# Modulation vectors of an adaLN block: from VectorE multiply-adds to fp32 matmuls in four column groups

## What was changed

The modulation chunks are no longer read by VectorE. TensorE multiplies each row block (moving, 128 x 512, plain float32) by its column of `csilu`, broadcast to 32 columns (stationary); row block k of a chunk goes to output partitions 32k to 32k+31 of one PSUM bank, and the two chunks of a block accumulate there. ScalarE copies the bank to a single `acc`, and TensorE sums it as before, with a column `quads` that picks one row of each group of 32 in place of the ones. Matmuls and copy of a block come at the end of a step, its sum at the end of the next step. A modulation chunk's buffer is released by TensorE (`ada_used`). In the dense layer the two chunks of a block now come behind the first two of six weight chunks, in four of the rounds.

```diff
-BEHIND_DENSE = [0] * 4 + [0, 1, 0] * 8
+BEHIND_DENSE = [0] * 4 + [1, 1, 0, 0, 0, 0] * 4
+QUAD = P // CK
+class Due:
+    def after(self, first, last):
+        done = ada_blocks(first, last)
+        for n in done:
+            if self.open is not None:
+                yield "sum", self.open
+            self.open = n
+            yield "pair", n
+        if not done and self.open is not None:
+            yield "sum", self.open
+            self.open = None
...
 (SyncE)
+                if g - RAW in b.adas:
+                    sp.wait_ge(ada_used, b.adas.index(g - RAW) + 1)
+                elif g >= RAW or b.raw.loops:
+                    sp.wait_ge(raw_done, b.raw.done(g - RAW, 2) - 2 * sum(n < g - RAW for n in b.adas))
...
 (TensorE)
-            def ada_sum(*which):
-                pe.wait_ge(raw_done, b.raw.done(b.raw.n - 1, 2))
+            def ada_pair(n):
+                pt = take_O()
+                for c, g in enumerate(b.adas[2 * n:2 * n + 2]):
+                    pe.wait_ge(landed[b.raw.slot(g)], (b.raw.before(g) + 1) * 16)
+                    for k in range(CK):
+                        at = c * CK + k
+                        ins = mm(pt[k * QUAD:(k + 1) * QUAD, :], csilu[:, at:at + 1].broadcast_to([P, QUAD]),
+                                 raw[b.raw.slot(g)][:, k * W:(k + 1) * W], c == 0, c == 1)
+                    ins.then_inc(ada_used, 1)
+                partials[0] = b.O.n - 1
+
+            def ada_sum():
+                pe.wait_ge(O_free[b.O.slot(partials[0])], b.O.before(partials[0]) + 1)
                 pt = take_T()
-                for i, n in enumerate(which):
-                    for k in range(4):
-                        ins = mm(pt[:, 4 * i + k:4 * i + k + 1], acc[ada_buffer(n)][:, k * P:(k + 1) * P], ones[:, 0:1])
+                for k in range(4):
+                    ins = mm(pt[:, k:k + 1], acc[:, k * P:(k + 1) * P], quads[:, 0:1])
                 ins.then_inc(T_full, 1)
...
             for j in range(FIRST):
-                ada_sum(j)
+                ada_pair(j)
+                ada_sum()
...
 (TensorE, dense layer)
                         gate_up(pA[0:2], G, g_free, 2, CK, W)
+                        ada_ended(at)
                         turn_a(CK)
                         gate_up(pA[2:4], U, u_free, 2, CK, W)
                         down(CK)
-                        ada_ended(at)
...
 (ScalarE)
+            def ada_copy(n):
+                act.wait_ge(ada_used, 2 * n + 2)
+                v = b.O.take()
+                copy(acc[:, :], pO[b.O.slot(v)][:, :]).then_inc(O_free[b.O.slot(v)], 1)
...
 (VectorE)
-            def ada_chunk():
-                for k in range(CK):
-                    src, sc = s[:, k * W:(k + 1) * W], csilu[:, c * CK + k:c * CK + k + 1]
-                    if c + k == 0:
-                        ins = V.tensor_scalar(dst[:, :], src, sc, None, ALU.mult)
-                    else:
-                        ins = V.scalar_tensor_tensor(dst[:, :], src, sc, dst[:, :], ALU.mult, ALU.add)
+            V.tensor_reduce(quads[:, :], ident.rearrange("p (k n) -> p k n", k=CK)[:, :, 0], AX_X, ALU.add).then_inc(quads_ready, 1)
```

More of the change, by code:

```diff
@@ L165, in __init__ @@
     def __init__(self):
-        self.raw, self.ada = Turn(RAW), Turn()
+        self.raw, self.adas = Turn(RAW), []
         self.hl, self.hl_in = Turn(HL), Turn(HL)
@@ L208 @@
 assert 2 * FIRST + sum(BEHIND.values()) == 2 * DEPTH * ADA
-def ada_buffer(n):
-    return n % 4
+QUAD = P // CK
 def ada_blocks(first, last):
@@ L219, in ada_blocks, with __init__ @@
     return range(count(first), count(last))
+class Due:
+    def __init__(self):
+        self.open = None
[8 more added lines that the diff above has]
+            yield "sum", self.open
+            self.open = None
 S_COUNT = {"cmp": 1, "sel": 2, "win": 2, "ret": 1, "fox": 2}
@@ L270, in build @@
         tmp = sb("tmp", [P, W])
-        acc = [sb(f"acc{i}", [P, W], at=(here[0] + 31) // 32 * 32 + 2048 * i) for i in range(4)]
+        quads = sb("quads", [P, 1])
+        acc = sb("acc", [P, W], at=(here[0] + 31) // 32 * 32)
         oT_hi[0] = sb("oTn_hi", [P, 4, SEQ], F32R)
@@ L374, in build @@
         csilu_ready = sem("csilu_ready")
+        ada_used = sem("ada_used")
+        quads_ready = sem("quads_ready")
         dve_link = sem("dve_link")
@@ L429, in _, with load, block8 @@
             b = Books()
-            def load(src, kb=CK):
+            def load(src, kb=CK, ada=False):
                 g = b.raw.take()
                 slot = raw[b.raw.slot(g)]
-                if g >= RAW or b.raw.loops:
-                    sp.wait_ge(raw_done, b.raw.done(g - RAW, 2))
+                if g - RAW in b.adas:
+                    sp.wait_ge(ada_used, b.adas.index(g - RAW) + 1)
+                elif g >= RAW or b.raw.loops:
+                    sp.wait_ge(raw_done, b.raw.done(g - RAW, 2) - 2 * sum(n < g - RAW for n in b.adas))
+                if ada:
+                    b.adas.append(g)
                 sp.dma_start(slot[:, :].rearrange("p (k n) -> p k n", k=kb), src).then_inc(landed[b.raw.slot(g)], 16)
-            def block8(w, c0):
+            def block8(w, c0, ada=False):
                 for k in range(KB // CK):
-                    load(chunk_rows(w, k * CK * P, c0))
+                    load(chunk_rows(w, k * CK * P, c0), ada=ada)
             sp.dma_start(tab[:, :], table).then_inc(tab_in, 16)
@@ L457, in mixed @@
                     for _ in range(BEHIND.get(b.hl.n, 0)):
-                        load(ada_chunk(n))
+                        load(ada_chunk(n), ada=True)
                         n += 1
@@ L472, in _ @@
             for j in range(FIRST - 1):
-                block8(a["ada_w"][0], j * W)
+                block8(a["ada_w"][0], j * W, True)
             for l in range(DEPTH):
@@ L478, in _ @@
             sp.dma_start(routw[:, :, :], a["router_w"][0].rearrange("(k p) e -> p k e", p=P)).then_inc(small_in, 16)
-            block8(a["ada_w"][0], (FIRST - 1) * W)
+            block8(a["ada_w"][0], (FIRST - 1) * W, True)
             n_ada = 2 * FIRST
@@ L577, in half_in @@
                 h = b.hl.take()
-                g = b.raw.take() if i == 0 else b.raw.n - 1
-                pe.wait_ge(raw_done, b.raw.done(g, 2) - (1 - i))
+                if i == 0:
+                    b.raw.take()
+                pe.wait_ge(raw_done, b.hl.done(h))
                 for _ in range(i * BEHIND.get(h // 2, 0)):
-                    b.raw.take()
+                    b.adas.append(b.raw.take())
                 return w_hi[b.hl.slot(h)], w_lo[b.hl.slot(h)]
@@ L630, in gate_row @@
                     ins.then_inc(A_full, 1)
+            due = Due()
             def ada_ended(first):
-                for n in ada_blocks(first, b.hl.n // 2):
-                    ada_sum(n)
+                for what, n in due.after(first, b.hl.n // 2):
+                    if what == "pair":
+                        ada_pair(n)
+                    else:
+                        ada_sum()
             def head(c0, h, t, w=HD):
@@ L648, in _ @@
                 turned([rows[l][0:ROWS, :]], P)
-            def ada_sum(*which):
-                pe.wait_ge(raw_done, b.raw.done(b.raw.n - 1, 2))
+            partials = [0]
+            def ada_pair(n):
[10 more added lines that the diff above has]
+                pe.wait_ge(O_free[b.O.slot(partials[0])], b.O.before(partials[0]) + 1)
                 pt = take_T()
-                for i, n in enumerate(which):
-                    for k in range(4):
-                        ins = mm(pt[:, 4 * i + k:4 * i + k + 1], acc[ada_buffer(n)][:, k * P:(k + 1) * P], ones[:, 0:1])
+                for k in range(4):
+                    ins = mm(pt[:, k:k + 1], acc[:, k * P:(k + 1) * P], quads[:, 0:1])
                 ins.then_inc(T_full, 1)
+            pe.wait_ge(csilu_ready, 1)
+            pe.wait_ge(quads_ready, 1)
             for j in range(FIRST):
                 for _ in range(2):
-                    b.raw.take()
-                ada_sum(j)
+                    b.adas.append(b.raw.take())
+                ada_pair(j)
+                ada_sum()
             def attention_scores(c, l):
@@ L883, in _ @@
                         down(CK)
-                        ada_ended(at)
+                    at = b.hl.n // 2
                     gate_up(pA[0:2], G, g_free, 1, KB, W // 2)
+                    ada_ended(at)
                     turn_a(CK)
@@ L1077, in _, with ada_ended @@
             nc.scalar.activation(csilu[:, :], cols[:, 0, R_C:R_C + 8], ACT.Silu).then_inc(csilu_ready, 1)
-            skip(b.T, DEPTH + FIRST)
-            skip(b.raw, 2 * FIRST)
+            skip(b.T, DEPTH)
+            def ada_copy(n):
+                act.wait_ge(ada_used, 2 * n + 2)
+                v = b.O.take()
+                copy(acc[:, :], pO[b.O.slot(v)][:, :]).then_inc(O_free[b.O.slot(v)], 1)
+            skip(b.raw, 2 * FIRST)
+            due = Due()
+            def ada_ended(first):
```

(47 more changed lines are left out.)

## The computation

```python
for l in range(DEPTH):                        # DEPTH = 2, x is 256 x 1024
    mod = silu(c) @ ada_w[l] + ada_b[l]       # c: 1 x 1024, ada_w[l]: 1024 x 6144
    sh1, sc1, g1, sh2, sc2, g2 = split(mod, 6)
    h = rms_norm(x, norm_mix[l]) * (1 + sc1) + sh1
    x = x + g1 * token_mixing(h, w_in[l], ...)     # w_in: 1024 x 7456, three mixers
    h = rms_norm(x, norm_ffn[l]) * (1 + sc2) + sh2
    f = swiglu(h, ...) if l % 2 == 0 else moe_ffn(h, ...)
    x = x + g2 * f
return rms_norm(x, final_norm)
```

## Baseline

| | |
|---|---|
| time, median of 3 (us) | 2280.14 (2279.96 to 2285.78) |
| profiled execution: time / span (us) | 2284.24 / 2282.4 |
| TensorE (PE) busy | 2029.5 us, 89% |
| VectorE (DVE) busy | 1670.7 us, 73% |
| ScalarE (ACT) busy | 1239.4 us, 54% |
| DMA | 534.54 MB, 234 GB/s in the mean |
| chain that ended last | PE 77%, DVE 14%, ACT 5% |

### One profiled run, no edit

One profiled execution on the slowest core, in us unless ns is written; L12 is line 12 of the kernel. 1 busy time (PEld: TensorE's weight loads), 2 busy tenths in 40 slices (PEclk: granted clock), 3 DMA queues, 4 the chain that ended last, 5 costly groups with the idle time before them and its releaser, 6 DMA issues.

```text
span 2282.4 us, 27552 instructions
## 1 busy us (share of the span) xinstructions
PE 2029.5 (89%) x9132; PEld 1634.3 (72%) x9140; DVE 1670.7 (73%) x2026; ACT 1239.4 (54%) x1572; POOL 85.1 (4%) x133
## 2 busy tenths in 40 slices
PE   2878879989997789889969999999999999999996
PEld 2767767767775677667758778687877868778685
DVE  6786354566666975355569888887988979889787
ACT  1434334434332433344337777676877767687684
POOL 0410000000000600000000000000000000000000
PEclk9988679989997878689979999999999999999998
DMA  8674113446662764015429989797997979899793
GB/s 304 234 277 169 38 56 129 148 131 224 235 203 92 246 233 148 19 61 164 164 89 365 320 314 364 264 368 269 359 357 272 366 263 368 313 328 360 268 366 120
DMA packets 275179, 534.54 MB, mean 234 GB/s; under 512 B 10720, under 2 KB 21168, under 8 KB 274992
## 3 DMA queue, kind: packets, MB, share of 16 engines
q1 hardware_dynamic: 275120, 533.74, 66.9%
HBM read 532.66 MB, written 1.05 MB: 234 GB/s over the span
## 4 chain that ended last, share of the span: by engine, by line
PE 77%; DVE 14%; ACT 5%; issue 2%; DVEq 2%; DMA 0%; SPq 0%; ACTq 0%
PE pA L568 16%; PE pA L569 16%; PE pA L570 16%; PE pO L568 6%; PE pO L569 6%; PE pO L570 6%; PE pT L615 4%; DVE w_lo L1339 4%; DVE acc L1355 4%; PE pA L573 3%; PE pT L573 3%; PE pO L573 2%; ACT S L1128 1%; ACT PT L1026 1%; ACT w_hi L1026 1%
## 5 line engine op out<-in xcount | busy, mean ns | idle before, releaser
L1339 DVE TENSOR_TENSOR w_lo<-raw,w_hi 128x1024 fp32r<-128x1024 f32 x914 | 1096.1, 1229 | 327.0 <-ACT w_hi L1026 309.0
L1026 ACT ACTIVATE w_hi<-raw 128x1024 fp32r<-128x1024 f32 x914 | 959.1, 1062 | 520.6 <-PE pA L570 394.6
L568 PE MATMUL pA<-w_hi,x_lo 128*128 128x512 f32 x896 | 360.2, 402 | 1.7 <-DVE x_lo L1808 0.8
L569 PE MATMUL pA<-w_lo,x_hi 128*128 128x512 f32 x896 | 354.2, 395 | 0.0
L570 PE MATMUL pA<-w_hi,x_hi 128*128 128x512 f32 x896 | 354.2, 395 | 0.0
L568 PE MATMUL pA<-w_hi,h_lo 128*128 128x512 f32 (+1 forms) x736 | 302.6, 411 | 30.9 <-DVE w_lo L1339 30.9
L569 PE MATMUL pA<-w_lo,h_hi 128*128 128x512 f32 (+1 forms) x736 | 297.2, 404 | 0.0
L570 PE MATMUL pA<-w_hi,h_hi 128*128 128x512 f32 (+1 forms) x736 | 296.6, 403 | 0.0
L568 PE MATMUL pO<-w_hi,aT_lo 128*128 128x512 f32 x536 | 218.5, 408 | 19.3 <-DVE yacc L1717 8.8
L569 PE MATMUL pO<-w_lo,aT_hi 128*128 128x512 f32 x536 | 216.8, 404 | 0.0
L570 PE MATMUL pO<-w_hi,aT_hi 128*128 128x512 f32 x536 | 216.5, 404 | 0.0
(11 more groups left out here) (226 smaller groups left out, 1827.1 us busy)
## 6 DMA issues: line engine op xcount, KB each, us to landing
raw<-in_moe_w SPq DMA_DIRECT2D x336, 1024.0 KB, 6.5
raw<-in_w_in SPq DMA_DIRECT2D x60, 1024.0 KB, 5.1
raw<-in_ada_w SPq DMA_DIRECT2D x48, 1024.0 KB, 5.3
raw<-in_ffn_w SPq DMA_DIRECT2D x33, 1024.0 KB, 5.2
raw<-in_w_out SPq DMA_DIRECT2D x8, 1024.0 KB, 5.0
raw<-in_cmp_k_w SPq DMA_DIRECT2D x4, 1024.0 KB, 5.5
raw<-in_cmp_v_w SPq DMA_DIRECT2D x4, 1024.0 KB, 5.7
raw<-in_w_read_nsa SPq DMA_DIRECT2D x4, 1024.0 KB, 5.1
```

Source lines behind the costliest of these rows:

```text
L568: nc.tensor.matmul(dst, xl, wh, start=first, stop=False, skip_group_check=True)
L569: nc.tensor.matmul(dst, xh, wl, start=False, stop=False, skip_group_check=True)
L1026: return nc.scalar.activation(dst, src, ACT.Copy)
L1339: V.tensor_tensor(w_lo[m][:, :], raw[s][:, i * HALF:(i + 1) * HALF], w_hi[m][:, :].bitcast(F32), ALU.subtract).then_inc(raw_done, 1)
```

## A guess before measuring

It took VectorE and TensorE to share the limit where the change acts. Gains of 3 us at the start and 8 us per mixing, with the dense layer paying 9 and regaining 5, gave about -15 us: 2264 us, range 2238 to 2310.

## On the chip

The kernel now needs 2.0% more time.

The changed kernel takes 2326.93 us (2324.36 to 2331.02, four runs) against 2280.86 us in the same comparison: ratio 1.0199, 95% interval 1.0185 to 1.0212, some 45 us slower. The profiled execution took 2324.59 us, its span is 2322.8 us.

A forecast was written before the change was run, and what follows sets the result against it.

The forecast's parts named there:

- adds no DMA bytes: Whole kernel: the change adds 192 plain fp32 matmuls and 24 ScalarE copies, but nothing to the loads.
- The price of the matmuls: Added modulation matmuls: about 0.9 us for one of 512 columns by itself, 2 to 2.5 us for a group of eight.
- four column groups run side by side: Modulation matmuls on TensorE: output column groups mostly overlap, so eight take 2 to 2.5 us, not 7.3; no row shows it.
- The strongest way it saw to the other side: Column groups run one after another: 58 us more per mixing, 29 us in the dense layer, about 2375 us; slower 0.22.
- The gain of the relieved VectorE: 3 us won at the start; each mixing wins most of TensorE's idle 24 or 19 us in its front part.
- Partly in idle time of the attention steps: Each mixing pays eight matmul groups, 16 to 20 us, some of it while TensorE idles there; net gain 8 us each.
- The dense layer: Pays four matmul groups, 9 us, and gets back some 5 us of waits for w_lo.

## Looking back

### Why the prediction was wrong

The prediction was 2264 us, some 15 us faster, in 2238 to 2310 us. Measured were 2326.93 us, 45 us slower.

- **What it left out: how long a modulation chunk keeps its load buffer.** It counted that the change adds no DMA bytes, and had no term for when the buffers come free. VectorE had read a modulation chunk right behind the weight chunk ahead of it; TensorE reads it at the end of the step. In the compression step, eight chunks for six buffers, the queue of loads stood still for 19.7 and 16.7 us until the modulation matmuls came (before, no wait there was over 4.9 us), the DMA share fell from 0.93 to 0.63, and the stretch from the fourth to the fifth projection block grew from 38 to 56 us in both layers: 35.6 of the 40 us by which the two profiled executions differ. That is the main cause. With the same matmuls done right behind each weight chunk (early release), the stretch took 39.7 and 39.3 us and the kernel 2298.15 us (1.0065 times before, in place of 1.0199). With the late release put into the old kernel alone it became 0.85% slower.
- **The price of the matmuls was right at full clock, and in part by luck.** It took 0.9 us for one of them from a row of sixteen that took 5.46 us, and 2 to 2.5 us for a group of eight on the guess that four column groups run side by side. The row's sixteen records are eight matmuls, for each plain fp32 matmul leaves two records (the added 192 leave 384). Read as sixteen, they give half the price. They also ran at a granted clock of 0.50 (1.2 GHz), the third figure from the end of this row of the old trace, which gives twice the price at full clock:

```profile
283.40:289.00 5.60, 5.51 (x17) 4.56 (x18) 1.40 (x3) 0.00 (x0) 0.00 (x0) 0.50 0.00 0
```

  The two errors cancel: four matmuls of 512 columns took 4.03 us, some 1.0 us each, at a granted clock of 1.00. A group of eight took 1.92 us there and 3.64 us at 0.50, so the guess of four side by side held. The strongest way it saw to the other side, groups one after another at 2375 us, did not happen: the kernel got slower by a cause it did not name.
- **The gain of the relieved VectorE was partly right.** It gave 3 us at the start and, in each mixing, most of TensorE's idle 24 and 19 us in the front part. Measured: 4 us at the start, 7 and 8 us in the first four blocks, and nothing in the compression stretch even with early release (38 to 39.5 us). That stretch held 12.3 and 11.3 us of the idle time. There the loads are nearly as tight as VectorE was, 0.93 before and 0.90 with early release, so TensorE's idle time was not VectorE's alone to give back.
- **"Partly in idle time of the attention steps" failed.** The stretch from the fifth to the ninth projection block went from 101.6 and 98.9 us to 106.1 and 111.9 us. It has to be read with the granted clock, 0.78 and 0.82 before, 0.84 and 0.79 after (length, busy time of each engine, granted clock, DMA share, GB/s):

```profile
153.60:255.20 101.60, 90.46 (x409) 74.61 (x410) 56.27 (x97) 36.50 (x70) 0.00 (x0) 0.78 0.42 144
...
819.90:918.80 98.90, 87.56 (x409) 72.46 (x410) 56.27 (x97) 36.35 (x70) 0.00 (x0) 0.82 0.44 148
```

```profile
160.10:266.20 106.10, 94.20 (x478) 74.19 (x479) 42.49 (x77) 37.83 (x73) 0.00 (x0) 0.84 0.50 178
849.10:961.10 112.00, 99.93 (x478) 79.05 (x479) 42.62 (x78) 38.21 (x74) 0.00 (x0) 0.79 0.48 169
```

  The first two rows are before, the others after. At the nearest clocks, 0.78 and 0.79, the stretch is 10 us longer. The trace says of what. TensorE's busy time there, in the three modulation groups after, then in the sums of `acc` after and before:

```profile
849.10:961.10 112.00, 5.77 (x48) 1.25 (x48) 0.00 (x0) 0.79 0.48 169
849.10:961.10 112.00, 4.21 (x32) 3.87 (x32) 0.00 (x0) 0.79 0.48 169
153.60:255.20 101.60, 2.84 (x24) 0.78 0.42 144
```

  The groups are 5.8 us, one more sum 1.4 us, and 1.0 us are the compression step's last matmuls, which in the old kernel ran ahead of the fifth block's copy, where the stretch begins. TensorE's idle time in the stretch did not shrink, 11.1 us before and 12.1 us after: it took in none of the groups. With early release and matmuls of a quarter of the columns the stretch still took 105.7 us at 0.82 and 109.7 us at 0.78, 7 and 8 us more than before at those clocks, so only a part is the matmuls' columns.
- **The dense layer came out near, but not by its terms.** It counted 9 us of matmuls less 5 us of returned waits for `w_lo`. The stage to the next layer's first copy took 4.7 us more, the four groups in it 7.7 us; but TensorE's waits in 450 to 700 us of the old trace hold none for `w_lo`, which were in the mixings. What gave the other 3 us back is not settled; with early release the stage took 7.8 us more.

So without the held buffers the trade is still a loss: early release was 0.65% slower than before, 15 us. The 147 us taken off VectorE gave back some 18 us in its profiled execution (2.4 us at the start, 7.4 and 8.1 us in the first four blocks of the layers), so most of them had not set the time; the stages behind lost more than that, and there the matmuls lie on TensorE's path for the most part. With a quarter of their columns the kernel took 18 us less, 2279.84 us, even with the old one.

### What to carry to other kernels

When a consumer of streamed data changes, ask first when its buffer comes free, and count the chunks of a step against the buffers: a load that waits for one late release holds back every load behind it. Work that leaves an engine at 73% for one at 89% needs idle time at the very place it lands on, and idle time that the loads cause is not given back by the relieved engine. Where a consumer's copy stands behind work that waits for the freed buffer, the release comes later still.

### What the runs showed of the hardware

Plain fp32 matmuls with 128 rows, 32 output columns and 512 moving columns, given in turn to the four groups of 32 output columns, took on average 0.24 us each (eight in 1.92 us) at a granted clock of 1.00 (2.4 GHz), and 0.46 us each (eight in 3.64 us) at 0.50 (1.2 GHz). Four with 128 output columns and 512 moving columns took 4.03 us, at 1.00. Each leaves two records in the trace. Over 128 moving columns four in the four groups took 0.42 us, not a quarter of the 1.06 us that four of 512 columns took.
